# Gates by tanh in the exponential's table set, and a variance taken earlier, in a decoder step on 8 cores

## The edit

The two gates are stored as tanh(z/2), and the instructions that multiply by a gate add the 1: on VectorE within the multiplication, on GpSimd by one more instruction over the whole of `ga`. The factor 1/2 goes into the scale of the sums of oa and ob. At the start, VectorE takes the variance ahead of the rest of chunk 0.

```diff
+GATE_SCALE = 0.5 * X_SCALE
@@ ScalarE, take_out
-                     X_SCALE if STAGE_OF[p] in ("oa", "ob") else 1.0).then_inc(low_out, 1)
+                     GATE_SCALE if STAGE_OF[p] in ("oa", "ob") else 1.0).then_inc(low_out, 1)
@@ ScalarE, second_half
                 if p == FIRST["oa"] - 1:
                     act.wait_ge(added, FIRST["gb"])
-                    nc.scalar.activation(ga[:, :, :], ga[:, :, :], ACT.Sigmoid).then_inc(ga_ready, 1)
+                    nc.scalar.activation(ga[:, :, :], ga[:, :, :], ACT.Tanh, scale=0.5).then_inc(ga_ready, 1)
                 if p == FIRST["oa"] + 1:
                     act.wait_ge(added, FIRST["oa"])
-                    nc.scalar.activation(gb[:, :, :], gb[:, :, :], ACT.Sigmoid).then_inc(gb_ready, 1)
+                    nc.scalar.activation(gb[:, :, :], gb[:, :, :], ACT.Tanh, scale=0.5).then_inc(gb_ready, 1)
@@ VectorE, start
+            variance(0, B_STAT)
             rest(0)
-            variance(0, B_STAT)
             rest(1)
             dve.wait_ge(spread_done, 1)
@@ VectorE, add
-                    last = stt(out=dest(p), in0=highs_, scalar=X_SCALE, in1=low_sums[:, p % LOWS], op0=ALU.mult, op1=ALU.add)
+                    last = stt(out=dest(p), in0=highs_, scalar=GATE_SCALE, in1=low_sums[:, p % LOWS], op0=ALU.mult, op1=ALU.add)
@@ VectorE, sum_up
-                    chain.link(tt(t_, t_, gb[:, tiles(p), :], ALU.mult))
+                    chain.link(stt(out=t_, in0=gb[:, tiles(p), :], scalar=1.0, in1=t_, op0=ALU.add, op1=ALU.mult))
@@ GpSimd, second_half
                 if stage == "oa":
-                    wait_added(pool, p)
                     if j == 0:
                         pool.wait_ge(ga_ready, 1)
+                        chain.link(nc.gpsimd.tensor_scalar(ga[:, :, :], ga[:, :, :], 1.0, None, ALU.add))
+                    wait_added(pool, p)
                     two(h_a[:, tiles(p), :], h_a[:, tiles(p), :], ga[:, tiles(p), :], ALU.mult).then_inc(h_a_ready, 1)
```

## The computation

```python
xn = rmsnorm(x, ln1_g)
u, v, q, k, va, ga, gb = split(xn @ w_in)
a = gelu(u) * (tril(sgu_w[g]) @ rmsnorm(gelu(v)) + sgu_b[g])
b = sliding_window_attention(q, k, va, sinks, slopes)     # softmax
h = sigmoid(ga) * (a @ w_oa) + sigmoid(gb) * (b @ w_ob)
x = x + h @ w_out
x = x + square(relu(rmsnorm(x, ln2_g) @ w_up)) @ w_down
y = rmsnorm(x, lnf_g)
```

## Where the time went without the edit

| | before |
|---|---|
| median of 3 runs | 283.5 us (282.67 to 284.06) |
| profiled execution | 283.12 us |
| its span on the slowest core (core 3) | 281.4 us |
| spans of the eight cores | 274.0 to 281.4 us |
| TensorE matmul busy | 256.7 us (91%) |
| VectorE busy | 234.4 us (83%) |
| ScalarE busy | 204.5 us (73%) |
| GpSimd busy | 62.4 us (22%) |
| HBM over the span | 259 GB/s |

### Its profile

The page is one execution under the profiler, slowest core; times in us unless marked ns, Lnnn a source line. Parts: engine busy times, 40 slices in busy tenths (PEclk is TensorE's granted clock), DMA queues, the critical chain, the costliest instruction groups (busy, mean ns, idle before and its releaser), DMA issues.

```text
span 281.4 us, 6273 instructions; the slowest of 8 cores (274.0 to 281.4 us)
## 1 busy us (share of the span) xinstructions
PE 256.7 (91%) x2434; PEld 241.6 (86%) x2434; DVE 234.4 (83%) x358; ACT 204.5 (73%) x331; POOL 62.4 (22%) x81
## 2 busy tenths in 40 slices
PE   3278999999999999799999997999999999999972
PEld 3268999899897988589999986999999999999971
DVE  1379969779997999864999969999999999989912
ACT  4468675685999999954856786767998969676600
POOL 3220080091005300012400020021442222053511
PEclk9999988999889999957988997998888899889997
DMA  6989999997878477993877673999999998999202
GB/s 174 308 293 277 327 300 290 317 334 197 294 225 307 181 240 245 294 293 103 280 264 217 230 274 97 299 321 348 335 328 319 291 336 276 293 339 358 108 0 76
DMA packets 21389, 73.07 MB, mean 260 GB/s; under 512 B 3024, under 2 KB 3408, under 8 KB 21360
## 3 DMA queue, kind: packets, MB, share of 16 engines
q1 hardware_dynamic: 21216, 72.66, 79.2%
q10 hardware_dynamic: 144, 0.02, 0.0%
HBM read 71.86 MB, written 1.06 MB: 259 GB/s over the span
## 4 chain that ended last, share of the span: by engine, by line
PE 78%; DVE 9%; issue 4%; ACT 3%; DMA 3%; POOL 1%; SPq 0%; POOLq 0%; DVEq 0%; ACTq 0%
PE ps L1202 44%; PE ps L1209 21%; DVE w_lo L582 5%; DMA raw<-weights 3%; PE ps L998 2%; PE ps L1096 2%; ACT w_hi L385 1%; PE ps L1078 1%; ACT x_cat L385 1%; PE ps L1025 1%; PE ps L1026 1%; PE ps L1029 1%; PE ps L1068 1%; PE ps L1037 1%; POOL rstd L889 1%
## 5 line engine op out<-in xcount | busy, mean ns | idle before, releaser
L582 DVE SCALAR_TENSOR_TENSOR w_lo<-raw,w_hi 128x1024 f16<-128x1024 f32 x132 | 165.9, 1279 | 6.7 <-ACT w_hi L385 6.3
L385 ACT ACTIVATE w_hi<-raw 128x1024 fp32r<-128x1024 f32 x129 | 133.5, 1050 | 21.3 <-DMA raw<-weights 20.9
L1202 PE MATMUL ps<-x_cat,w_hi 128*128 128x260 f32 x608 | 98.7, 309 | 2.7 <-DVE x_cat L630 1.5
L1202 PEld LDWEIGHTS ps<-x_cat,w_hi 128*128 128x128 f32 x608 | 84.4, 207 | 5.0 <-issue 3.2
L1209 PE MATMUL ps<-x,w_lo 128*128 128x130 f16 x608 | 52.0, 233 | 1.9 <-DVE w_lo L582 1.9
L1209 PEld LDWEIGHTS ps<-x,w_lo 128*128 128x128 f16 x608 | 37.9, 103 | 5.7 <-DVE w_lo L582 2.1
L385 ACT ACTIVATE low_sums<-ps 128x260 f32<-128x260 f32 x54 | 20.1, 373 | 30.3 <-PE ps L1209 30.3
L1202 PE MATMUL ps<-r_cat,w_hi 128*128 128x260 f32 x256 | 40.0, 301 | 0.0
L1202 PEld LDWEIGHTS ps<-r_cat,w_hi 128*128 128x128 f32 x256 | 34.1, 199 | 0.0
L919 POOL TENSOR_TENSOR r_cat<-relu,r_cat 128x260 fp32r<-128x260 f32 x16 | 15.1, 948 | 35.7 <-ACT r_cat L385 35.6
L1209 PE MATMUL ps<-r,w_lo 128*128 128x130 f16 x256 | 21.1, 227 | 0.0
(11 more groups left out here) (184 smaller groups left out, 305.9 us busy)
## 6 DMA issues: line engine op xcount, KB each, us to landing
raw<-weights SPq DMA_DIRECT2D x132, 512.0 KB, 6.6
x<-x_own SPq DMA_DIRECT2D x2, 260.0 KB, 3.3
y_out<-y SPq DMA_DIRECT2D x2, 260.0 KB, 2.1
xp<-x_prev SPq DMA_DIRECT2D x1, 512.0 KB, 11.6
mix_w<-sgu_t SPq DMA_DIRECT2D x1, 512.0 KB, 8.1
mix_b<-sgu_b SPq DMA_DIRECT2D x1, 512.0 KB, 12.1
kv_out<-kv SPq DMA_DIRECT2D x1, 260.0 KB, 6.0
kt_dec<-cache_kt SPq DMA_DIRECT2D x1, 128.0 KB, 4.8
```

Source lines behind the costliest of these rows:

```text
L385: return nc.scalar.activation(dst, src, ACT.Copy, scale=scale)
L582: stt(out=w_lo[:, c % RING], in0=raw[:, c % RAW], scalar=W_SCALE, in1=w_hi[:, c % RING].bitcast(F32), op0=ALU.mult, op1=ALU.subtract).then ...
L1202: mm(ps[:, slot(p) + j, 0:2 * TT], w_hi[:, c % RING, i, j * P:(j + 1) * P], x_[:, k, :, :].rearrange("p a t -> p (a t)"), start=(k == 0), ...
```

## Measured

New time over old: 0.9885, so faster.

The changed kernel takes 279.25 us (median of 20 runs, 276.5 to 280.77) where the kernel before takes 282.77 us in the same comparison; the ratio is 0.9885, 95% interval [0.9858, 0.9912]. That is 3.3 us faster, between 2.5 and 4.0. Some executions of any of these kernels are slower at a lower granted clock; the ratios are of the others alone, so they can differ a little from the quotient of two medians.

A forecast was written before the change was run, and what follows sets the result against it. TensorE was taken to wait behind a serial chain of other engines at the start and first gate. 2.0 + 1.3 + 0.7 = 4.0 us, less some for the weights' stream: 3.7 us, so 279.8 us, between 277.6 and 282.0.

The forecast's parts named there:

- The start: Kernel start: variance taken earlier moves normalizing and the first matmuls up by VectorE's whole idle time, 2.0 us, most of it lasting.
- The pause at the gate: First gate: Tanh from the already loaded set removes ScalarE's table load, 1.3 us, leaving TensorE idle about 1.35 us of 2.63.
- The clock behind the pause: After the first gate's pause: a pause half as long may spare TensorE's half clock on some cores; counted 0.7 us.
- The work added elsewhere: The added GpSimd instruction runs while GpSimd is idle, and VectorE's gating keeps its instruction count; no cost in the sum.

## Review

### Why the total was right and the sum behind it was not

The forecast was 279.8 us in a range of 277.6 to 282.0; measured were 279.25 us against 282.77, a ratio of 0.9885 [0.9858, 0.9912]. **The main cause is the gate**: with the gates as tanh alone the kernel takes 278.47 us against 282.18 (ratio 0.989), and with the variance's move alone 282.85 us (ratio 1.003). Two errors of the sum cancelled.

- **The start was to give 2.0 us, most of it lasting. It gave no time that can be seen.** The prediction let the normalizing and the first products move up by VectorE's whole idle time. Both halves of this step failed.
  - *The early variance hardly moves the start.* In the profiled executions the first product starts at 14.91 us on average with the variance early (40 cores) and at 15.26 us with it late (24 cores): 0.35 us. (Before and after alone, one execution each, 15.96 and 14.37 us are the medians, and most of that difference is scatter between executions.) The idle time of 1.96 us was read on the slowest core; three of the eight cores before had only 0.59 to 0.84 us and started their products at 14.3 to 14.5 us. And the prediction left GpSimd's power at its length, while the earlier variance puts it beside two rests of VectorE instead of one at most: it took 2.75 us on 11 of the 40 cores and on none of the 24, and those 11 idled 1.97 us as before.
  - *Where a core does start early, the lead is lost again.* TensorE's next dependence was not followed: the sums over the previous block's squares, which ScalarE makes behind copies that wait for the transfers of the weights. With the variance early the wait for them was 1.5 us in the changed kernel (median, up to 2.7 us), half clock came behind it on six of eight cores, and the first product with the previous block came at 35.3 us instead of 33.1 us. Over all kernels with the squares in their old place, the 22 cores that started before 15 us came to that product at 33.97 us on average, and the 18 later ones, with starts 1.9 us behind, at 33.68 us. With ScalarE's squares moved up, ahead of a copy of weights that waits for its transfer, the wait is zero and the kernel takes 275.4 us, whether the variance is early (275.35 us) or late (275.36 us); there the 17 early cores came to that product at 31.18 us and the 7 late ones, 1.7 us behind at the start, at 32.81 us. So an early start lasts once the squares are out of its way, as far as cores that differ by chance can tell, but the early variance is not what brings it.
- **The pause at the gate was to shrink by 1.3 us, the table load's 1.28 us.** It shrank by 1.42 us, from 2.63 to 1.21 us, on all cores. The mechanism was right. Tanh is served by the tables that the exponentials left loaded: the profile has four loads instead of five. The Trainium skill, "ScalarE: Activation LUTs", section "Table sets: the hidden batching unit", lists tanh in the exponential's set; the trace agrees. The same page, section "What ACT_TABLE_LOAD costs", puts a switch at about 1283 ns for the load and about 1380 ns for a drain, 2.66 us together. The load is 1.28 us here, the sigmoid starts 0.02 us after its end, and the pause lost only 1.42 us; no drain shows, and the measurement decides.
- **The clock behind the pause was given 0.7 us. It is worth about 2 us.** This term was mis-sized. The gate's stage, from the first product with `a` to the first with `b`, lasts 17.2 us with the short pause where no half clock falls into it, so 18.6 us with the long one. With the long pause (the kernel before and the one with the variance's move alone, 16 cores) it averages 21.57 us, 3.0 us above that; with the short pause (all five profiles with the tanh and no extra copy, 40 cores) 18.35 us, 1.2 us above. The stage comes in steps: with the short pause 17.2, 18.7 or 20.1 us, with the long one 20.1, 21.35 or 22.8 us. No half clock at all had 18 of the 40 cores with the short pause, and none of the 16 with the long one. Pause and clock together are 3.2 us, where 3.1 us was measured for the kernel with the gates alone.
- **At the gate it is the length of ScalarE's work, not its kind.** With a 1.07 us copy put where the table load was, tanh and all else kept, the pause is 2.17 us, all eight cores have half clock behind it, and the stage is 20.9 us again (median). The kernel takes 279.91 us (ratio 0.9929), so about 1 us of the gain goes back at the slowest core and 2.3 us at the median core; why the slowest core loses less stays open.
- **The work added elsewhere has no cost that shows in the time**, as forecast. GpSimd's addition takes 3.46 us after 24.25 us of idle time. VectorE's gating takes 0.43 us with or without the addition of 1. Beside the addition and the multiplication that follows it, VectorE's `w_hi` takes 0.91 us instead of 0.68 and the copy `b` 0.84 instead of 0.28, while a `w_lo` takes 1.23 instead of 1.64: 0.4 us more together. No run takes the addition out alone.

### What to carry to other kernels

A short piece of work ahead of something that TensorE waits for costs twice, by its own time and by the half clock after the pause; price both, core by core, since the clock's part differs between the cores of one execution. Before a gain at the start is counted, ask beside what the moved instruction will now run, then follow the engine that starts earlier to its next dependence and ask what paces that: here it was a queue of copies behind transfers, and one square moved up in it was worth as much as the whole change. Read an idle time on all cores before it goes into a sum, for the slowest core's may be among the longest, and on several executions, for the median start of one execution moved by over a microsecond with nothing changed that bears on it.

### What the runs showed of the hardware

GpSimd's small power (128x2) takes 0.70, about 1.7 or 2.75 us, and a tenth of a microsecond in its start decides which. The kernel before, core 0, where it begins ahead of VectorE's `w_lo`:

```profile
10.88 0.71 POOL L889 TENSOR_TENSOR rstd<-var,mhalf 128x2 f32<-128x2 f32 x1 [7.33 <-DVE var L603]
10.93 1.23 DVE L582 SCALAR_TENSOR_TENSOR w_lo<-raw,w_hi 128x1024 f16<-128x1024 f32 x1
```

On core 3 of the kernel before `w_lo` begins at 12.48 us and the power at 12.58 us, for 1.70 us: it ends 0.6 us after `w_lo` does, as if it had stood until then. All 64 cores of the eight profiles fit this. On 24 the power began while no `w_lo` ran, and took 0.70 or 0.71 us. On 40 it began beside one and ended 0.55 to 0.6 us after that one's end, for 1.6 to 1.8 us in all, or, on 11 of them, after the end of a second `w_lo` that followed the first without a gap, for 2.75 us. More than half of the 1.96 us of idle time that the prediction counted is this: the cores where the power took 0.7 us in the kernel before idled 0.59 to 0.84 us. The Trainium skill, "GPSIMD Engine Reference", section "1. Specifications", says that GpSimd shares its interfaces to SBUF with VectorE and contends with VectorE's instructions of two SBUF inputs; `w_lo` is one, and these rows fit. No run moved the two against each other with all else kept. GpSimd's multiplication of the previous block (128x1024) took 1.92 or 1.93 us on seven cores of the kernel before and 6.46 us on the eighth, so a span of GpSimd read on one core is no price.
